# Routing from the rows ahead of LayerNorm, in column halves, in a one-core hybrid decoder layer with a mixture of experts

## The edit

The router no longer reads the LayerNorm output. With z the rows ahead of LayerNorm, mean m and reciprocal root r, the logits are `r * (z @ W') + b'`, where `W'` is the router matrix scaled by the gain, with its column mean taken off (this stands for the subtraction of m), and `b'` is the bias plus the offset times the matrix. So three things are new. `fold_ln` and `fold_totals` on VectorE make `W'` and `b'`, with one transpose and one matmul of TensorE and two small loads of the LayerNorm vectors by SP. `turn_z(n)` and `router(n)` work on one column half of one tile (n from 0 to 7, 4 transposes and 4 matmuls each), so half 0 can be turned while half 1 has yet to be projected. `logits(t)` adds the two halves' products, times r. The LayerNorm itself stays, and now waits for the turn, as it overwrites z.

```diff
@@ SP @@
+            for r, name in ((0, "ln1_g"), (KD, "ln1_b")):
+                sp.dma_start(ln_rows[r:r + KD, :], io[name][0].rearrange("(k p) -> k p", p=P)).then_inc(router_in, 16)
...
                 if n == 20:
-                    sp.wait_ge(routed, TT)
+                    sp.wait_ge(routed, 2 * TT)
@@ ScalarE @@
-            def x2t_out(t):
-
+            def store_x2(t):
                 act.wait_ge(x2_ok, t + 1)
                 act.dma_start(x2_dram[t * P:(t + 1) * P, :], x2[:, t, :]).then_inc(x2_stored, 16)
-                act.wait_ge(x2_turned, t + 1)
...
+            def zt_out(n):
+                act.wait_ge(z_turned, n + 1)
+                if n >= 4:
+                    act.wait_ge(routed, n - 3)
...
+                copy(z_t[:, n % 4, :], bank[:, 4 + n % 2, :]).then_inc(zt_ok, 1)
 
             for t in range(TT):
-                if t:
-                    x2t_out(t - 1)
+                zt_out(t)
+            for t in range(TT):
+                if t == TT - 1:
+                    store_x2(t - 1)
+                    zt_out(TT + t)
                 act.wait_ge(x2_var, t + 1)
                 act.activation(scale_v[:, 0:1], mv[:, 1:2], ACT.Sqrt).then_inc(x2_std, 1)
...
@@ VectorE @@
                 dve.tensor_scalar(mv[:, 1:2], mv[:, 1:2], EPS, None, ALU.add).then_inc(var, 1)
+                if ln is ln1:
+                    dve.wait_ge(z_turned, TT + t + 1)
                 step(dve.scalar_tensor_tensor(xt, xt, mv[:, 0:1], ln[:, 0, :], ALU.subtract, ALU.mult))
...
+            def fold_ln():
+                dve.wait_ge(router_in, 96)
+                step(dve.memset(ones[:, :], 1.0))
+                dve.wait_ge(ln_turned, 1)
+                step(tt(wb3, w3, bank[:, 7, KD:2 * KD]..., ALU.mult))
+                step(tt(w3, w3, bank[:, 7, 0:KD]..., ALU.mult))
+                step(dve.tensor_reduce(w_sum[:, 36:72], wb3..., AX, ALU.add))
+                dve.tensor_reduce(w_sum[:, 0:36], w3..., AX, ALU.add).then_inc(w_summed, 1)
+            def fold_totals():
+                dve.wait_ge(w_totals, 1)
+                step(tt(b_rt[:, :], b_rt[:, :], bank[:, 7, 100:136], ALU.add))
+                dve.scalar_tensor_tensor(w3, bank[:, 7, 64:100]..., -1.0 / D, w3, ALU.mult, ALU.add).then_inc(w_folded, 1)
+            def logits(t):
+                dve.wait_ge(routed, TT + t + 1)
+                parts = [bank[:, 7, 0:36]] if t == TT - 1 else [bank[:, 6, 36 * t:36 * t + 36], bank[:, t, 0:36]]
+                for x, part_ap in enumerate(parts):
+                    if x:
+                        step.wait()
+                    step(dve.scalar_tensor_tensor(lg[:, t, :], part_ap, rstd[:, t:t + 1], base, ALU.mult, ALU.add))
+                    base = lg[:, t, :]
             for half in range(2):
                 for t in range(TT):
                     n = TT * half + t + 1
+                    if n == 2 * TT:
+                        logits(0)
+                        logits(1)
                     dve.wait_ge(proj_ok, n)
...
                     half_stats(t, half)
+                    if n == 2:
+                        fold_ln()
+                    if n == 3:
+                        fold_totals()
...
-            dve.wait_ge(routed, TT)
...
+            logits(2)
+            logits(3)
@@ TensorE @@
-            for t in (2, 3):
-                project(0, t, range(KD))
             pe.wait_ge(ret_out, 8 * HEADS + 8)
+            pe.wait_ge(router_in, 96)
+            pe.transpose(bank[:, 7, 0:2 * KD], ln_rows[0:2 * KD, :], ident[0:2 * KD, 0:2 * KD]).then_inc(ln_turned, 1)
+            project(0, 2, range(2))
+            turn_z(0)
+            project(0, 2, range(2, 4))
+            turn_z(1)
+            project(0, 2, range(4, KD))
+            pe.wait_ge(w_summed, 1)
+            pe.matmul(bank[:, 7, 64:136], ones[:, :], w_sum[:, :], start=True, stop=True).then_inc(w_totals, 1)
+            project(0, 3, range(2))
+            turn_z(2)
+            project(0, 3, range(2, KD))
+            for n in range(3):
+                router(n)
             for t in range(TT):
                 pe.wait_ge(z_ok, t + 1)
-                project(1, t, range(KD))
-                if t:
-                    if t >= 2:
-                        router(t - 2)
-                    turn_x2(t - 1)
-            router(TT - 2)
-            turn_x2(TT - 1)
-            router(TT - 1)
+                project(1, t, range(2))
+                turn_z(TT + t - 1)
+                project(1, t, range(2, KD))
+                router(TT + t - 1)
+            turn_z(2 * TT - 1)
+            router(2 * TT - 1)
...
-            keep_warm(12)
+            keep_warm(16)
```

More of the change, by code:

```diff
@@ L173, in layer @@
         x2 = at("x2", 64, [P, TT, D])
-        x2_t = at("x2_t", 192, [P, 2, D])
+        z_t = at("z_t", 192, [P, 4, D // 2])
+        w_b, ones, w_sum = at("w_b", 198, [P, KD * 36]), at("ones", 199.125, [P, P]), at("w_sum", 199.625, [P, 72])
         m_raw = [at(f"m_raw{n}", kb, [P, 2048]) for n, kb in enumerate((80, 88, 96, 104, 112, 120, 40, 48, 56, 0, 8, 144, 152, 160, 168, 176, 184, 16, 24, 32, 192))]
@@ L228, in layer @@
         slot_i, red, res = rt("slot_i", 32, I32), rt("red", 4), rt("res", 64)
+        ln_rows, rstd = rt("ln_rows", P), rt("rstd", TT)
         assert rt_kb[0] <= 204.25
@@ L264, in layer @@
         proj_ok, z_ok, x2_var, x2_std, x2_ok = (sem(n) for n in ("proj_ok", "z_ok", "x2_var", "x2_std", "x2_ok"))
-        x2_turned, x2t_ok, routed, x2_stored = sem("x2_turned"), sem("x2t_ok"), sem("routed"), sem("x2_stored")
+        z_turned, zt_ok, routed, x2_stored = sem("z_turned"), sem("zt_ok"), sem("routed"), sem("x2_stored")
+        ln_turned, w_summed, w_totals, w_folded = sem("ln_turned"), sem("w_summed"), sem("w_totals"), sem("w_folded")
         router_in, consts_ok = sem("router_in"), sem("consts_ok")
@@ L715, in _ @@
             assert nxt == U_END
-            def x2t_out(t):
+            def store_x2(t):
                 act.wait_ge(x2_ok, t + 1)
                 act.dma_start(x2_dram[t * P:(t + 1) * P, :], x2[:, t, :]).then_inc(x2_stored, 16)
-                act.wait_ge(x2_turned, t + 1)
-                if t >= 2:
-                    act.wait_ge(routed, t - 1)
-                if t == 0:
+            def zt_out(n):
+                act.wait_ge(z_turned, n + 1)
+                if n >= 4:
+                    act.wait_ge(routed, n - 3)
+                if n == 0:
                     act.wait_ge(qk_split, 4 * HEADS)
-                copy(x2_t[:, t % 2, :].rearrange("p (b n) -> p b n", b=2), bank[:, 4:6, :]).then_inc(x2t_ok, 1)
+                copy(z_t[:, n % 4, :], bank[:, 4 + n % 2, :]).then_inc(zt_ok, 1)
             for t in range(TT):
-                if t:
-                    x2t_out(t - 1)
+                zt_out(t)
[3 more added lines that the diff above has]
+                    zt_out(TT + t)
                 act.wait_ge(x2_var, t + 1)
                 act.activation(scale_v[:, 0:1], mv[:, 1:2], ACT.Sqrt).then_inc(x2_std, 1)
-            x2t_out(TT - 1)
+                if t < TT - 1:
+                    if t:
+                        store_x2(t - 1)
+                    zt_out(TT + t)
+            store_x2(TT - 1)
             act.wait_ge(exp_ok, 1)
@@ L1109, in half_stats, with layer_norm @@
                 step(dve.bn_stats(stats[:, 12 * t + 6 * half:12 * t + 6 * half + 6], x2[:, t, 512 * half:512 * half + 512]))
-            def layer_norm(t, ln, var, std, ok):
+            def layer_norm(t, ln, var, std, ok, inv=scale_v[:, 1:2]):
                 xt = x2[:, t, :]
@@ L1117, in layer_norm @@
                 dve.tensor_scalar(mv[:, 1:2], mv[:, 1:2], EPS, None, ALU.add).then_inc(var, 1)
+                if ln is ln1:
+                    dve.wait_ge(z_turned, TT + t + 1)
                 step(dve.scalar_tensor_tensor(xt, xt, mv[:, 0:1], ln[:, 0, :], ALU.subtract, ALU.mult))
                 dve.wait_ge(std, t + 1)
-                step(dve.reciprocal(scale_v[:, 1:2], scale_v[:, 0:1]))
+                step(dve.reciprocal(inv, scale_v[:, 0:1]))
                 step.wait()
-                dve.scalar_tensor_tensor(xt, xt, scale_v[:, 1:2], ln[:, 1, :], ALU.mult, ALU.add).then_inc(ok, 1)
+                dve.scalar_tensor_tensor(xt, xt, inv, ln[:, 1, :], ALU.mult, ALU.add).then_inc(ok, 1)
@@ new lines, in _ @@
+            w3, wb3 = w_rt[:, :].rearrange("p (k n) -> p k n", k=KD), w_b[:, :].rearrange("p (k n) -> p k n", k=KD)
+            def fold_ln():
+                dve.wait_ge(router_in, 96)
+                step(dve.memset(ones[:, :], 1.0))
+                dve.wait_ge(ln_turned, 1)
+                step(tt(wb3, w3, bank[:, 7, KD:2 * KD].unsqueeze(2).to_broadcast([P, KD, 36]), ALU.mult))
+                step.wait()
+                step(tt(w3, w3, bank[:, 7, 0:KD].unsqueeze(2).to_broadcast([P, KD, 36]), ALU.mult))
+                step(dve.tensor_reduce(w_sum[:, 36:72], wb3.rearrange("p k n -> p n k"), AX, ALU.add))
+                step.wait()
```

(68 more changed lines are left out.)

## The program it belongs to

```python
x = _layer_norm(DEEPNORM_ALPHA * x + merged @ w_out, ln1_g, ln1_b)
moe = _hier_moe(x, w_group, b_group, w_exp_router, b_exp_router, w_e_gate, w_e_up, w_e_down)
return _layer_norm(DEEPNORM_ALPHA * x + moe, ln2_g, ln2_b)

# in _hier_moe, for each of 512 tokens
g_logits = xt @ w_group + b_group                 # 4 groups
g_idx = argmax(g_logits);  g_w = softmax(g_logits)[g_idx]
e_logits = (xt @ w_exp_router + b_exp_router)[group g_idx]   # 8 of 32 experts
top_v, top_i = top_k(e_logits, 2)
weights = g_w * softmax(top_v)
# each chosen expert: silu(x @ w_gate[e]) * (x @ w_up[e]) @ w_down[e], added by weight
```

## The kernel as it stood

| | |
|---|---|
| median of 3 runs | 1304.07 us (1304.04 to 1304.97) |
| profiled execution, its own time | 1305.17 us |
| profiled execution, span | 1303.5 us |
| TensorE busy | 1262.4 us, 97% of the span |
| VectorE / ScalarE / GpSimd busy | 655.4 / 406.6 / 63.7 us |
| mean granted TensorE clock | 0.986 |
| chain that ended last, by engine | TensorE 95%, VectorE 2%, ScalarE 1%, DMA 1% |

### Its profile

One profiled execution on the slowest core, in us unless ns is written; L12 is line 12 of the kernel. 1 busy time (PEld: TensorE's weight loads), 2 busy tenths in 40 slices (PEclk: granted clock), 3 DMA queues, 4 the chain that ended last, 5 costly groups with the idle time before them and its releaser, 6 DMA issues.

```text
span 1303.5 us, 16037 instructions
## 1 busy us (share of the span) xinstructions
PE 1262.4 (97%) x6122; PEld 859.0 (66%) x6122; DVE 655.4 (50%) x938; ACT 406.6 (31%) x568; POOL 63.7 (5%) x70
## 2 busy tenths in 40 slices
PE   7999999999999999999999998999999999999992
PEld 6888887887888888888888887344444444444441
DVE  5496666336446347347434855144444444444447
ACT  4766755222433333333343402111111111111111
POOL 1000000000000000000015101000000000000000
PEclk9999999999999999999999997999999999999997
DMA  7322222353323323223222499899999999999991
GB/s 244 89 85 78 85 79 73 92 168 92 98 65 101 93 64 97 82 79 97 81 81 84 132 419 384 315 414 408 414 413 412 409 414 414 414 408 413 406 408 75
DMA packets 166056, 286.11 MB, mean 219 GB/s; under 512 B 9952, under 2 KB 107344, under 8 KB 166000
## 3 DMA queue, kind: packets, MB, share of 16 engines
q1 hardware_dynamic: 162224, 276.81, 57.7%
q0 software_dynamic: 2624, 4.33, 0.9%
q10 hardware_dynamic: 1152, 4.19, 0.8%
HBM read 285.17 MB, written 4.33 MB: 222 GB/s over the span
## 4 chain that ended last, share of the span: by engine, by line
PE 95%; DVE 2%; ACT 1%; DMA 1%; issue 0%; SPq 0%; DVEq 0%; ACTq 0%; POOLq 0%
PE bank L1331 19%; PE bank L1333 19%; PE bank L1332 19%; PE bank L1583 18%; PE bank L1612 9%; PE bank L1636 5%; PE bank L1573 2%; PE bank L1605 1%; PE bank L1503 1%; PE bank L1431 1%; DMA vec_rows<-in_b_merge_dram 0%; DVE x L1122 0%; DVE stats L1109 0%; DVE x L1118 0%; DMA xg<-x_dram,first_x 0%
## 5 line engine op out<-in xcount | busy, mean ns | idle before, releaser
L807 DVE TENSOR_TENSOR w_lo<-raw,w_hi 128x1024 fp32r<-128x1024 f32 x120 | 148.4, 1238 | 184.8 <-ACT w_hi L529 183.5
L1583 PE MATMUL bank<-m_raw,xe 128*64 128x512 f32 x1024 | 235.1, 602 | 0.7 <-ACT xe L529 0.7
L803 DVE TENSOR_TENSOR x<-x,bank 128x1024 f32<-128x1024 f32 x124 | 145.8, 1217 | 163.1 <-PE bank L1636 163.1
L1331 PE MATMUL bank<-xt_hi,w_hi 128*128 128x512 f32 x576 | 225.0, 391 | 2.2 <-ACT merge L618 1.0
L1333 PE MATMUL bank<-xt_hi,w_lo 128*128 128x512 f32 x576 | 224.2, 389 | 0.0
L1332 PE MATMUL bank<-xt_lo,w_hi 128*128 128x512 f32 x576 | 224.1, 389 | 0.0
L529 ACT ACTIVATE w_hi<-raw 128x1024 fp32r<-128x1024 f32 x120 | 126.2, 1057 | 172.2 <-PE bank L1333 172.1
L1583 PEld LDWEIGHTS bank<-m_raw,xe 128*64 128x64 f32 x1024 | 68.3, 137 | 129.3 <-issue 128.2
L1331 PEld LDWEIGHTS bank<-xt_hi,w_hi 128*128 128x128 f32 x576 | 108.1, 188 | 25.4 <-ACT merge L618 1.4
L1333 PEld LDWEIGHTS bank<-xt_hi,w_lo 128*128 128x128 f32 x576 | 108.1, 188 | 22.7
L1332 PEld LDWEIGHTS bank<-xt_lo,w_hi 128*128 128x128 f32 x576 | 108.2, 188 | 21.9
(11 more groups left out here) (250 smaller groups left out, 1701.6 us busy)
## 6 DMA issues: line engine op xcount, KB each, us to landing
m_raw<-in_w_e_gate_dram SPq DMA_DIRECT2D x64, 1024.0 KB, 18.7
m_raw<-in_w_e_up_dram SPq DMA_DIRECT2D x64, 1024.0 KB, 18.6
m_raw<-in_w_e_down_dram SPq DMA_DIRECT2D x64, 1024.0 KB, 18.7
raw<-in_w_in_dram SPq DMA_DIRECT2D x88, 512.0 KB, 3.9
raw<-in_w_ret_o_dram SPq DMA_DIRECT2D x16, 512.0 KB, 3.3
raw<-in_w_lru_o_dram SPq DMA_DIRECT2D x16, 384.0 KB, 3.3
raw<-in_w_out_dram SPq DMA_DIRECT2D x8, 512.0 KB, 3.7
x_rows<-in_x_dram ACTq DMA_DIRECT2D x4, 512.0 KB, 5.9
```

The costliest lines, as they stand in the source:

```text
L803: return dve.tensor_tensor(dst, a, b, op)
L807: return dve.tensor_tensor(dst, a, b_r.bitcast(F32), ALU.subtract)
L1331: pe.matmul(dst, sh, mh, start=first and x == 0, stop=False)
L1583: last = pe.matmul(bank[side:side + ROWS, 0, :], xe[:, 4 * half + k, :], w[:, FE * k:FE * k + FE], start=half == 0 and k == 0, stop=half = ...
```

## Forecast, written ahead of the run

The chain is nearly all TensorE with a fixed expert stage, so the first expert's start decides. 5.5 + 5.0 + 2.5 - 6.8 + 1.5 + 0 = +7.7 us on 1304.07 gives 1311.8 us, range 1305.0 to 1316.5.

## Timing with the edit

Slower: a run takes 0.62% more time than it did.

The changed kernel takes 1312.24 us (median of 4 runs, 1311.7 to 1313.65) against 1304.05 before. The ratio is 1.0062, with a 95% interval of 1.005 to 1.0074: 8.2 us slower. The forecast was 1311.8.

A forecast was written before the change was run, and what follows sets the result against it.

The forecast's parts named there:

- TensorE's wait for the first sum: Before the first turn, TensorE stands from 751.5 us until VectorE's sum, late behind the transfer of x, is done: +5.0 us.
- half clock behind it: Behind that wait in the projection, TensorE's granted clock falls to half for some microseconds: +2.5 us, bounds 0 and 4.0.
- work ahead of the last sum: Extra half turns, half products and small operations put into TensorE's dense stretch before the last projection's end: +5.5 us.
- tail up to the choice: From the last sum to the choice of experts: 11.8 us shrinks to 5.0, a saving of 6.8 us.
- choice to gather: From the choice of experts to the first gather's issue: no separate term in the prediction's sum, listed as 0.
- gather: First gather of rows, ahead of the first expert, meets DMA engines full of weight loads: +1.5 us, bounds -1.3 and +2.8.
- clock further on: TensorE's clock in list products, keep-warm runs and first expert: taken as 0, between -2.5 and +2.9 us.
- Rival A: At the first turn: x lands in time and the clock holds, so faster by 3.8 us, 1300.3 us; chance 0.09.

The follow-up runs named there:

- e4: Kernel before, with unused TensorE transposes and products (12 and 16 in all) put into half 1 of the projection: 1308.73 us, ratio 1.0027.
- e1: Changed kernel with half 0's three turns moved later, behind tile 2 and four slices of tile 3: 1306.97 us, ratio 1.0014.
- e2: Changed kernel with x loaded as four tiles, each with its own semaphore, ahead of the LayerNorm rows: 1306.64 us, ratio 1.0015.
- e3: Kernel before, with only a TensorE wait for the first sum added after two slices of tile 2 in half 0: 1310.23 us, ratio 1.0042.
- e5: Changed kernel with weight loads 18 to 20 held until the first gather has landed: 1310.37 us, ratio 1.0049.
- e6: Changed kernel with longer keep-warm runs, 30 and 26 unused matmuls for 16 and 14: 1311.62 us, ratio 1.0054.
- e8: Changed kernel with the edits of e2, e5 and e6 together: 1303.37 us, ratio 0.9992 against the kernel before.
- e9: e8 with the second keep-warm run cut from 26 to 15 matmuls: 1301.93 us, ratio 0.9982 against the kernel before.
- e10: Kernel before, with weight loads 18 to 20 held until the first gather has landed: 1304.63 us, ratio 0.9999.
- e7: Kernel before, with x loaded as four tiles ahead of the LayerNorm rows: 1304.68 us, ratio 0.9998.

## Afterwards

### Why the prediction was right

Taken from the profiled execution, term by term:

| term | forecast, us | measured, us | how |
|---|---|---|---|
| TensorE's wait for the first sum | +5.0 | +4.7 | wait of L1553 |
| half clock behind it | +2.5 | +1.7 | first turn 1.11 for 0.44, six matmuls 2.38 for 1.36 |
| work ahead of the last sum | +5.5 | +5.7 | 11.1 + 1.0 - 4.7 - 1.7 |
| tail up to the choice | -6.8 | -6.7 | 5.15 for 11.84 |
| choice to gather | 0 | +0.2 | 10.95 for 10.78 |
| gather | +1.5 | +2.6 | 7.17 for 4.58 |
| clock further on | 0 | 0 | first expert 8.78 both times |

The sum is 8.2 against 7.7. The work is what is left of the last sum's shift when the other terms are taken off, and not read by itself; e4 checks it, with 5.2 us for insertions of 4.8 by their rows.

- **The wait** was the deciding term, and e1, e2 and e3 confirm it from three sides. It could be read from the trace before: a sum that starts at 755.81 us behind a transfer, and a TensorE that would ask for it at 751.5.
- **The work and the tail** come out within 0.2 us. By themselves they leave a gain of 1.0 us. With the wait taken away (e1, e2) the changed kernel was still 0.0014 and 0.0015 slower than before, 1.8 and 2.0 us. The gather's longer landing (7.26 and 6.67 us for 4.58) eats the gain and accounts for most of this.
- **Two sizes were off**, both inside their bounds. The half-rate stretch cost 1.7 us in the profile of the changed kernel and some 3 in those of e3, e5 and e6, behind a wait of 4.5 to 4.8 us: it has no fixed price. The gather was mis-sized, 2.6 us for 1.5: I took the median of all gathers, and 7.2 is near the dearest of them. The mechanism, full DMA engines, is borne out by e5. That the sum comes within 0.5 us is in part luck, as the clock and the wait (0.8 and 0.3 too dear) offset the gather (1.1 too cheap).
- By the rule cited from the Trainium skill, "DMA: Bandwidth & Descriptors", "Queues, rings and completion order", a short transfer on its own queue should not stand behind the weights. The trace does not agree with the conclusion that I drew from it: 7.17 us beside full engines, 4.33 with the loads held. What in the transfer is slowed is not shown.
- By the Trainium skill, "TensorE: Matmul & The Clock Gate", "Back-to-back issue gap", the added work would have been an estimated 4.3 us. The measured 5.7 does not agree with that figure, and agrees with the rows.
- Rival A took the right view of what the wait was worth, but with the wait gone the clock did not hold and the gather stayed dear. Both had to be dealt with as well (e8, e9) to come below the kernel before.

### What to carry to other kernels

When work is moved to an earlier place in an engine's in-order queue, list everything that it waits for and read when each of these is ready today; a transfer that is late behind cover shows in the trace as an idle wait of another engine, and costs nothing until somebody asks for it sooner. Where a critical tail is shortened by moving work into a dense stretch, the two nearly cancel (here 5.7 against 6.7 us), and what remains is decided by small things: one wait, one transfer's neighbours, the clock. Those are worth testing each by itself and then together, as the keep-warm run had to be cut once the gather came sooner.

### What the runs showed of the hardware

The clock's price for the same program differs between executions. e10, which differs from the kernel before only in held loads, ranged from 1300.01 to 1306.48 us. The fastest execution had a mean granted clock of 0.992, the three of 1306.3 us and more had 0.985. The fastest is the profiled one. There the last router product ran at full clock, with the same two waits of 1.1 us ahead of it as before:

```profile
794.01 1.98 PE L1505 MATMUL bank<-w_rt,x_t 128*128 128x36 f32 x16 [1.11 <-ACT x_t L531]
```

In the kernel before it took 3.64 us. In the profiles of e3 and e4, which have this tail too, it took 3.64 us as well, and in that of e7 1.99. So with the same waits and the same order in the tail, TensorE's clock fell in three executions and held in two. This product alone makes 1.7 us of difference and the first expert (7.09 or 8.78 us) as much again, so a term of the clock read from a single profile of such a tail needs a range and not a value.
